# A two-block transformer kernel: other orders of issue in the hybrid layers and at the borders of the feed-forward stages, with fewer and larger copies to the heads

**Profile.** One profiled execution on the slowest core, in us unless ns is written; L12 is line 12 of the kernel. 1 busy time (PEld: TensorE's weight loads), 2 busy tenths in 40 slices (PEclk: granted clock), 3 DMA queues, 4 the chain that ended last, 5 costly groups with the idle time before them and its releaser, 6 DMA issues.

```text
span 2267.0 us, 39013 instructions
## 1 busy us (share of the span) xinstructions
PE 2211.4 (98%) x13460; PEld 1971.0 (87%) x13460; DVE 1124.1 (50%) x2117; ACT 830.8 (37%) x1270; POOL 1342.6 (59%) x704
## 2 busy tenths in 40 slices
PE   8989999899999999999999999999999999999999
PEld 7989999898888888878888888888888988999999
DVE  6754568544665543277655423655522511243653
ACT  5355453554532222243222222322222413665444
POOL 6765787648665554323655544555544644558997
PEclk9999999999999999999999999999999999999999
DMA  8842468523365543312655432555533422225555
GB/s 289 276 152 96 147 242 278 189 90 131 117 238 200 196 147 95 103 66 86 223 186 199 137 103 92 203 192 185 195 90 95 163 103 102 103 84 186 182 169 159
DMA packets 112399, 356.35 MB, mean 157 GB/s; under 512 B 13224, under 2 KB 21928, under 8 KB 111920
## 3 DMA queue, kind: packets, MB, share of 16 engines
q1 hardware_dynamic: 112304, 355.07, 46.5%
HBM read 347.40 MB, written 1.05 MB: 154 GB/s over the span
## 4 chain that ended last, share of the span: by engine, by line
PE 82%; DVE 6%; issue 4%; POOL 3%; ACT 2%; DMA 1%; SPq 1%; DVEq 0%; POOLq 0%; ACTq 0%
PE ps L1984 22%; PE ps L1985 22%; PE ps L1986 22%; POOL w_low L1107 3%; PE ps L2033 1%; PE ps L2035 1%; PE ps L2034 1%; PE ps L2152 1%; PE ps L2485 1%; PE ps L2120 1%; DMA raw<-in_w_dram 1%; DVE ps L1347 1%; PE ps L2185 1%; PE ps L1996 1%; SPq L496 1%
## 5 line engine op out<-in xcount | busy, mean ns | idle before, releaser
L1107 POOL TENSOR_TENSOR w_low<-raw,w_high 128x1024 fp32r<-128x1024 f32 (+3 forms) x542 | 1200.3, 2224 | 663.7 <-ACT w_high L603 662.6
L603 ACT ACTIVATE w_high<-raw 128x1024 fp32r<-128x1024 f32 (+3 forms) x544 | 537.3, 989 | 1060.6 <-PE ps L1986 823.3
L1984 PE MATMUL ps<-h_high,w_high 128*128 128x256 f32 (+2 forms) x2704 | 889.2, 329 | 16.9 <-DVE rot L1284 5.1
L1985 PE MATMUL ps<-h_low,w_high 128*128 128x256 f32 (+2 forms) x2704 | 879.4, 325 | 0.0
L1986 PE MATMUL ps<-h_high,w_low 128*128 128x256 f32 (+2 forms) x2704 | 879.2, 325 | 0.0
L1984 PEld LDWEIGHTS ps<-h_high,w_high 128*128 128x128 f32 x2704 | 511.8, 189 | 65.3 <-DVE rot L1284 6.1
L1985 PEld LDWEIGHTS ps<-h_low,w_high 128*128 128x128 f32 x2704 | 512.8, 190 | 42.9
L1986 PEld LDWEIGHTS ps<-h_high,w_low 128*128 128x128 f32 x2704 | 513.0, 190 | 42.6
L1984 PE MATMUL ps<-act_high,w_high 128*128 128x512 f32 (+1 forms) x770 | 266.2, 346 | 0.0
L1985 PE MATMUL ps<-act_low,w_high 128*128 128x512 f32 (+1 forms) x770 | 265.6, 345 | 0.0
L1986 PE MATMUL ps<-act_high,w_low 128*128 128x512 f32 (+1 forms) x770 | 265.6, 345 | 0.0
(11 more groups left out here) (243 smaller groups left out, 2272.8 us busy)
## 6 DMA issues: line engine op xcount, KB each, us to landing
raw<-in_w_dram SPq DMA_DIRECT2D x216, 512.0 KB, 3.4
raw<-in_wu_dram SPq DMA_DIRECT2D x176, 512.0 KB, 4.2
ada<-in_ada_dram SPq DMA_DIRECT2D x144, 512.0 KB, 3.6
raw<-in_wd_dram SPq DMA_DIRECT2D x64, 384.0 KB, 3.1
raw<-in_wd_dram SPq DMA_DIRECT2D x64, 320.0 KB, 2.9
raw<-in_wv_dram SPq DMA_DIRECT2D x24, 408.0 KB, 5.0
heads<-rot SPq DMA_DIRECT2D x96, 64.0 KB, 3.4
ada<-in_cond_dram SPq DMA_DIRECT2D x6, 512.0 KB, 4.8
```

The source lines that it names most:

```text
L603: e.activation(wh[:, c % RING, at_:at_ + w], raw[:, c % RING, 0:w], ACT.Copy).then_inc(hi_done, 1)
L1107: e.tensor_tensor(wl[:, c % RING, at_:at_ + w], raw[:, c % RING, 0:w], wh[:, c % RING, at_:at_ + w].bitcast(F32), ALU.subtract).then_inc(l ...
L1984: e.matmul(ps[:, bank, to:to + n], wh[:, j, w], hi, start=(first and t == tiles[0]), stop=False)
L1985: e.matmul(ps[:, bank, to:to + n], wh[:, j, w], low, start=False, stop=False)
```

**Timings so far.**

| what | value |
|---|---|
| time, median of 3 runs | 2269.53 us (2267.81 to 2269.68) |
| profiled execution | 2268.79 us, span 2267.0 us, 39013 instructions |
| TensorE (PE) busy | 2211.4 us (98%) |
| GpSimd busy | 1342.6 us (59%) |
| VectorE busy | 1124.1 us (50%) |
| ScalarE busy | 830.8 us (37%) |
| DMA | 356.35 MB, mean 157 GB/s |
| mean granted TensorE clock | 0.996 |

**Reference program.**

```python
def hybrid_layer(x, ...):                      # twice
    proj = rmsnorm(x, norm_g) @ w_in           # queries, keys, values, gates of three attentions
    ya = moba_attention(rope(a_q), rope(a_k), a_v) * silu(a_g)      # causal, 6 heads
    yb = dsa_attention(rope(b_q), rope(b_k), b_v,
                       rope(i_q), rope(i_k), i_w) * silu(b_g)
    yc = dilated_mixture(rope(c_q), rope(c_k), c_v) * silu(c_g)
    gates = sigmoid(m_g)                       # three, 1024 wide each
    merged = gates[0] * (ya @ w_br_a) + gates[1] * (yb @ w_br_b) + gates[2] * (yc @ w_br_c)
    return x + merged @ w_out

def dsa_attention(...):                        # the 64 best keys of each query only
    idx_score = einsum(relu(iq @ ik), i_w) + causal mask
    sel = top_k(idx_score, 64)
    ...                                        # softmax over the selected keys

def second_block(x, c, ctx, ...):              # modulated by ada_w of the conditions
    # layer 0: half FFN, Fourier mix (fft2, real part) @ four_w + four_b, half FFN
    # layer 1: half FFN, retention with rope and decay, half FFN
    # each part: x + gate * part(rmsnorm(x) * (1 + scale) + shift); FFN = (silu(h@wg) * (h@wu)) @ wd
    return rmsnorm(x, final_g)
```

**Modification.**

- Copies to the heads: 52 DMAs a layer become 20 (8 of 256 KB, 8 of 128 KB, 4 single rows), issued in the last round of qk and the last round of vn.
- qk: VectorE runs the rotation of the next pair of chunks ahead of the modulation row of the pair before it.
- Index: its logits go to TensorE before the last value chunk; the scores of the first query tile are summed before the softmax units, those of the second in single steps within units 3 to 7. In each unit the finish of the unit before comes ahead of the top-k round. In the last layer three rows of the modulation are finished within units 22 to 24 instead of after the units.
- br: the products that need the two last banks come later in the chunk; the copy of the merged row goes from VectorE to ScalarE.
- Borders: up0 begins with four chunks in halves instead of three, and its sums of squares come later among them; the Fourier projection multiplies its own four tiles of two chunks before it waits for the others; the half-width chunks at the end of a down stage use weight tiles at another offset.
- up3: eight chunks use the input that is not yet normalised (258 columns); the 36 others use a normalised copy (256 columns) made meanwhile.

The diff, cut to its core:

```diff
 
-            def heads_of(d0, g):
-
-                e.wait_ge(emptied_d, 4 + d0 + RING * g + RING)
-                for jq in range(4):
+            def heads_of(d0, g, n, parts):
+
+                e.wait_ge(emptied_d, 4 + d0 + RING * (g + n))
+                for jq in parts:
                     for r in range(2):
                         dst = 64 * (jq % 2) + 32 * r
-                        e.dma_start(head_tiles[dst:dst + 32, bass.ds(2 * g, 2), jq // 2, :],
-                                    rot_tiles[32 * jq:32 * jq + 32, bass.ds(2 * g, 2), r, :]).then_inc(heads_in, 16)
...
-                                e.wait_ge(c_silu, 2 * L + 2)
+                        if j % 2 and i > 1:
                             ada_row(r0 + 2 * (i - 1) + j // 2, j // 2)
-                    if i >= 3:
-                        heads_of(d0, i - 3)
+                        if i == QK // RING - 1:
+                            heads_of(d0, 0, 4, (j,))
+                    if i == 1:
+                        for slot in range(2):
+                            e.wait_ge(c_silu, 2 * L + slot + 1)
+                            ada_row(r0 + slot, slot)
                 m1 = m0 + QK
                 for i in range(VN // RING):
                     for j in range(RING):
                         chunk(m1 + RING * i + j, j, WV, wv_d, VN * L + RING * i + j)
                         if i == 0 and j % 2:
                             ada_row(r0 + ADA_L - 2 + j // 2, j // 2)
-                    heads_of(d0, QK // RING - 3 + i)
-                for jq, half in ((2, 1), (3, 0)):
-                    for r in range(2):
-                        dst = 64 * half + 32 * r
-                        e.dma_start(heads[dst:dst + 32, NPOS // 2, :],
-                                    rot[32 * jq:32 * jq + 32, QK - 2 + r, :]).then_inc(heads_in, 16)
+                        if i == 2 and j < 2:
+                            heads_of(d0, 4, 2, (2 * j, 2 * j + 1))
+                        if i == 2 and j == 2:
+                            for jq, half in ((2, 1), (3, 0)):
+                                for r in range(2):
+                                    dst = 64 * half + 32 * r
...
-                phase(laps("br"), W8, W8)
+                d0 = of_layer("br", L)[1]
+
+                def merged_high(i, j):
+                    e.wait_ge(emptied_d, 4 + d0 + RING * i + j + 1)
+                    e.activation(flat(hh, RING * i + j, 0, T), hn[:, j % 2, 0:T], ACT.Copy).then_inc(norm_hi, 1)
+
+                phase(laps("br"), W8, W8, merged_high)
...
+                def rotate_pair(i, j):
+                    e.wait_ge(chunk_done, 1 + m0 + RING * i + j + 2)
+                    e.wait_ge(emptied_d, 4 + d0 + RING * i + j)
+                    rotate(j, rope_rs, flat(rot, RING * i + j), flat(rot, RING * i + j + 1), emptied_d, 2)
+
+                def modulate_pair(i, j):
+                    modulate(ADA_L * L + 2 * i + j // 2, ADA_L // 2 * L + i, j // 2)
+
+                rotate_pair(0, 0)
                 e.tensor_copy(rs[:, 0:T], ps[:, 7, 0:T]).then_inc(rs_kept, 1)
                 e.reciprocal(rs_token[:, :], rs_token[:, :]).then_inc(dve_step, 1)
-                own(3)
-                m0, d0, _, _ = of_layer("qk", L)
-                e.sem_inc(passed, 1)
-                with turns(e, QK // RING, (step, 6)) as i:
-                    for j in (0, 2):
-                        e.wait_ge(chunk_done, 1 + m0 + RING * i + j + 2)
-                        e.wait_ge(emptied_d, 4 + d0 + RING * i + j)
-                        rotate(j, rope_rs, flat(rot, RING * i + j), flat(rot, RING * i + j + 1), emptied_d, 2)
-                        if j == 0:
-                            e.wait_ge(c_silu, 2 * L + 2)
-                        modulate(ADA_L * L + 2 * i + j // 2, ADA_L // 2 * L + i, j // 2)
+                own(1)
+                rotate_pair(0, 2)
+                e.wait_ge(c_silu, 2 * L + 2)
+                modulate_pair(0, 0)
...
-                def index_scores(qt):
+                def index_step(qt, h):
                     w = P * (qt + 1)
                     acc = idx[:, qt, 0:w]
...
+                    if h == 0:
+                        e.wait_ge(relu_done, n_relu())
+                        e.tensor_scalar(acc, relu[qt][:, 0, 0:w], iw[:, qt, 0:1], None, ALU.mult).then_inc(dve_step, 1)
+                        own(1)
+                    elif h < 4:
+                        e.scalar_tensor_tensor(out=acc, in0=relu[qt][:, 2 * (h % 2) + h // 2, 0:w], scalar=iw[:, qt, h:h + 1],
+                                               in1=acc, op0=ALU.mult, op1=ALU.add).then_inc(dve_step, 1)
+                        own(1)
+                    else:
+                        e.tensor_tensor(idx[:, qt, w - P:w], idx[:, qt, w - P:w], tri, ALU.add).then_inc(dve_step, 1)
+                        own(1)
...
                 n_nsplit(2 * KT)
+                for h in range(5):
+                    index_step(0, h)
...
                         gated(YT_AT[u])
+                    if u:
+                        finish(u - 1)
+                    if L == LAYERS - 1 and u in ROWS_AT:
+                        finish_row(0, ROWS_AT[u])
                     if u < TT * (TOPK // 8):
                         qt, n = divmod(u, TOPK // 8)
-                        if n == 0:
-                            index_scores(qt)
                         top_round(qt)
+                        if 3 <= u < 8:
+                            index_step(1, u - 3)
                         if n == TOPK // 8 - 1:
                             pick(qt)
-                    if u:
-                        finish(u - 1)
...
+                def head(pl, lo, n):
+                    tile, half = pl
+                    return heads[64 * half:64 * half + 64, tile, lo:lo + n]
+
+                def index_logits():
+                    e.wait_ge(heads_in, 320 * L + 320)
+                    tile_ready(KT - 1)
+                    for qt in range(TT):
+                        w = P * (qt + 1)
+                        if qt == 1:
+                            e.wait_ge(emptied_d, 4 + d0 + 8)
+                        for ih in range(4):
+                            pos = IQ + ih
+                            key = (24, 0) if pos % 2 == 0 else (23, 1)
+                            bank, lo = 6 - 4 * qt + ih % 2, w * (ih // 2)
+                            end = e.matmul(ps[:, bank, lo:lo + w], head((pos // 2, pos % 2), P * qt, P), head(key, 0, w),
+                                           start=True, stop=True)
+                        end.then_inc(logits, 1)
+
                 for g in range(VG):
...
                     else:
                         e.wait_ge(emptied_d, 4 + d0 - 2 + 2 * g)
                     for c in range(4):
+                        if (g, c) == (VG - 1, 3):
+                            index_logits()
                         e.wait_ge(lo_done, RING + m0 + 4 * g + c + 1)
                         natural(c, c, VW, 2 * g, TT, c == 0, c == 3, T).then_inc(chunk_done, 1)
 
-
-                e.wait_ge(heads_in, 832 * L + 832)
...
+                        products(bank + 1, j, range(3, 5), 0, h, T, T, True, False, ready)
+                        if j == 0:
+                            for b in range(2):
+                                e.wait_ge(freed[b], BANK_USES * L + BANK_USES)
                         products(bank + 2, j, range(6, 8), 0, h, T, T, True, True, ready)
-                        products(bank + 1, j, range(3, 6), 0, h, T, T, True, True, ready).then_inc(chunk_done, 1)
+                        products(bank + 1, j, range(5, 6), 0, h, T, T, False, True, ready).then_inc(chunk_done, 1)
                 if L == LAYERS - 1:
                     e.wait_ge(context_sq, 1)
...
+                e.tensor_copy(flat(ah, p, 0, T), hn[:, j, 0:T]).then_inc(act_hi, 1)
+
+            def last_scale(k):
+                if k >= 2:
+                    e.wait_ge(last_split, k - 1)
+                e.scalar_tensor_tensor(out=ps[:, 6 + k % 2, 0:T], in0=xk(k, 1)[:, 0, :], scalar=gain[:, 5, k:k + 1, 0],
+                                       in1=ps[:, 5, 0:T], op0=ALU.mult, op1=ALU.mult).then_inc(last_scaled, 1)
+
+            def last_low(k):
+                e.wait_ge(last_high, k + 1)
+                e.scalar_tensor_tensor(out=last_h[1][:, k, :], in0=ps[:, 6 + k % 2, 0:T], scalar=mod_shift(1, 6)(k, 0),
+                                       in1=last_h[0][:, k, :].bitcast(F32), op0=ALU.add, op1=ALU.subtract)\
+                    .then_inc(last_split, 1)
+
+            for p in range(UNSCALED // 2):
+                unscaled_pair(p)
+                last_scale(2 * p)
+                if p:
+                    last_low(2 * p - 1)
+                last_scale(2 * p + 1)
+                last_low(2 * p)
+            last_low(KT - 1)
+            with turns(e, (2 * FT - UNSCALED) // RING, (n_act, 2)) as i:
                 for j in range(2):
```

(130 more changed lines are left out.)

125 lines of the change are left out of this document (60 added, 65 removed).

**After the run.** The edit hardly moved the run time (-0.25%).

The changed kernel takes 2263.26 us (median of 7 runs, 2259.88 to 2265.41) against 2267.81 us before in the same comparison: a ratio of 0.9975, with a 95% interval of 0.9964 to 0.9985. It is faster by some 5 us, where 21 were forecast. The profiled execution took 2264.01 us with a span of 2262.2 us; TensorE is busy 2205.5 us of it, so its idle time is 56.7 us, no less than the 55.6 us of before.

A forecast was written before the change was run, and what follows sets the result against it. The prediction took TensorE to bound the kernel, with only its waits and lowered clock to win: 19 us of waits plus 5 us of clock make 24, less 3 for the copies, so 2269.5 - 24 + 3, about 2248.5 us, range 2237 to 2260.

The forecast's parts named there:

- the gain expected in the softmax units: Softmax units: with the finish put first and the index sums spread out, some 7 us of the 9.7 us wait for outputs come back.
- TensorE bounds the kernel, and only its waits can be won: Whole kernel: TensorE is busy 2211.4 of 2267.0 us; at most its 55.6 us idle, plus lowered-clock cost, can be won.
- Rotations ahead of the modulation rows: In qk: the rotation no longer stands behind a modulation row, which wins 4 of 5.1 us of waits.
- the copies cost 3 us: End of qk: 2 MB of copies to the heads within one round may make weights queued behind them late; 3 us taken off.
- the way in which the time could end on the other side: Large copies delay weights and index logits; TensorE stalls 10 to 15 us a layer, clock falls: about 2277 us; chance slower 0.05.
- The branch stage: Branch stage: three modulation rows gone from its front and the copy on ScalarE give 3 of 4.6 us of waits.
- the later sums at up0: At up0: later sums of squares win 2 of 2.7 us of waits.
- small waits: At the index logits and the Fourier projection: small waits should add about 3 us of gain.
- The clock gives back 5 us: TensorE's granted clock falls after long waits, losing about 3.5 and 3.2 us; without those waits 5 us come back.

**Why the prediction was wrong.**

The forecast was 21 us of gain, to 2248.5 us; the measurement was about 5 us, a ratio of 0.9975 (0.9964 to 0.9985). The main cause is that the gain expected in the softmax units did not come: VectorE's steps of the index sum are held up by GpSimd, and moving them put more of them beside its operations (11 of 20 took over 1 us, 7 before). With the running sum moved to PSUM, and one copy a layer added for it, the changed kernel takes 0.9912 of before (0.9881 to 0.9943), 2254.27 us against 2271.97, and between single profiles of it and of the change the two unit stretches (first score pair to last transpose of the outputs, in each layer) lose 13.7 us. The second cause is the bunched copies to the heads: alone in the kernel before they cost 16 us (2289.02 against 2273.04). Sorted roughly by stretches of the profile, the units were to give 7 us and lost 4.2, the rotations less the copies were to give 1 and the stages concerned lost 5.1, and all the rest was to give 13 with the clock and gave 14.1.

- *TensorE bounds the kernel, and only its waits can be won.* Right as a bound: its idle time was 55.6 us before. It is 56.7 us after; the waits named went, and others took their place.
- *Finishing an output ahead of the top-k round and spreading the index sum gives 7 us.* This step failed. The wait for outputs went (9.7 us), but 5.9 us for the first gates came, and that for probabilities rose from 1.2 to 8.8 us. The two unit stretches took 272.1 us before and 276.3 and 275.0 us in two profiles after. The prediction took a sum as a fixed piece of work that can be moved. In the trace a step of it (256 elements) takes 0.48 us while GpSimd is idle and up to 2.5 us while GpSimd works on low weights, ending less than 0.3 us after GpSimd's operation. In the second layer five steps stand in a row in front of the first gates, and three of them met the last three of five such operations in a row (from 409.11 to 420.90 us); TensorE then waited 3.7 us for the first gates. The steps in single units held VectorE up ahead of the maxima that the probabilities need. With the steps short (sums in PSUM) the wait for the gates is gone, that for probabilities is 3.8 us, and the two stretches take 262.6 us, 9.5 less than before. How much of the 9.5 us the new order gives stays open: short steps are a gain in themselves (8.5 us for all, with the two copies, against 22.6 before), and the old order was not run with them. Putting the old order back in the changed kernel, with the sums in SBUF, gave 2260.74 us against 2264.41 in the same rounds, with overlapping intervals.
- The Trainium skill, "SBUF — State Buffer", section "Who interferes with whom", says that a VectorE instruction with two SBUF inputs, or in a two-port mode, and a GpSimd instruction that reads SBUF block one another for the whole instruction, and whichever issues first goes first. The trace agrees: 2.51 us for the step that began 0.02 us after GpSimd's, 0.49 us for the same step, again 0.02 us after GpSimd's, once its output lay in PSUM.
- *Rotations ahead of the modulation rows give 4 us, the copies cost 3 us.* The price of the copies is the other term that failed. The waits for rotations went from 5.1 us to none, but a new stall at the end of qk, where the DMA engines had been 0.96 busy at 329 GB/s in the second layer before, took it back and more. With 2 MB of copies in the last round the first value weights needed 13.88 and 14.89 us (5.31 before in the first layer), TensorE stood for 5.25 and 4.99 us, and after the first of these ran at 0.59 of its clock for 7 us. The mechanism was foreseen, as the way in which the time could end on the other side, with stalls of 10 to 15 us a layer; the term in the sum, 3 us, was mis-sized. Qk and value stages together, with the branch stage of the first layer, took 5.1 us more than before. With the small copies put back the change takes 0.9948 (0.9932 to 0.9963), some 6 us less; the stretches up to the first value matmul are then 0.8 and 5.0 us shorter than before, but the value stages 1.2 and 5.5 us longer. Moving the large copies into the value rounds took the stall out of qk and put 19.5 us of waits there (0.9969). How much of the stall is lack of room and how much the large copies as such is not settled: with half of each modulation row left out the waits of 5.6 and 5.1 us fell to 3.0 and 3.4.
- *The branch stage gives 3 us, the later sums at up0 2 us, small waits 3 us.* Right, and a little low. From the last transpose of the second layer to the Fourier stage the kernel wins 8.6 us: the waits of 3.1 (branches) and 2.7 us (sums of squares) are gone, and the granted clock over 65 us rises from 0.95 to 1.00, 3.2 us. The Fourier stage and the borders to the retention win 3.8 us more, the rest to the end 1.7 us.
- *The clock gives back 5 us.* It failed in sum. Clock was won in the branch stage (3.2 us) and in part at the units (0.94 to 0.97 over 58 us), and given back behind the new stalls: 0.59 over 7 us and 0.88 over 28 us are 2.9 and 3.4 us of full-speed work. The mean granted clock is 0.996 before and after.

**What to carry to other kernels.**

Before an instruction is moved off a critical chain, look at what its duration hangs on: the same step took 0.48 or 2.5 us by what another engine did beside it, and changing where the sum lies made the two unit stretches 13.7 us shorter, where moving the step won nothing. Here, beside DMA engines that were nearly full, fewer and larger copies were no gain in themselves: bunched, they held up the weights queued behind them, and spread, they were paid for in the next stage. Waits that vanish in a list count only together with those that take their place: sum the stretch.

**What the runs showed of the hardware.**

- VectorE's steps of the index sum from SBUF to SBUF wait for GpSimd's operation: 2.27 to 2.51 us instead of 0.48 (256 elements) where they begin just after it. With the sum written to PSUM and read from there, all eight such steps took 0.49 us, six of them while GpSimd's operation ran.
- While the large copies are in flight the DMA engines are 1.05 to 1.07 busy and move 241 to 242 GB/s; before, with copies of 64 KB among the loads, they were 1.02 busy at 367 GB/s from 67 to 73 us. What sets the lower rate was not tried.
- After a wait of 5.25 us TensorE's granted clock was 0.59 over the next 7 us, nearer the lower of its two levels (1.2 of 2.4 GHz), though it was busy for 6.83 of them.
